# Second block of a two-block layer: norm factors applied behind the products, sums of squares with tokens on partitions

### Which function is being tuned?

```python
def rms_norm(x, g):
    y = x * lax.rsqrt(jnp.mean(x * x, axis=-1, keepdims=True) + EPS)
    return y * g

def second_block(x, ...):
    h = rms_norm(x, mix_norm_g)
    z_a, q, k, v, gate_logits = jnp.split(h @ w_in, splits, axis=-1)
    y_a = chunked_spatial_gating(gelu(z_a), ...)           # u * mixed(rms_norm(v))
    y_b = dilated_mixture_attention(rope(q), rope(k), v)
    gates = sigmoid(gate_logits.reshape(b, s, 2, D))
    merged = gates[:, :, 0] * (y_a @ w_branch_a) + gates[:, :, 1] * (y_b @ w_branch_b)
    x = x + merged @ w_out
    h2 = rms_norm(x, ffn_norm_g)
    a, val = jnp.split(h2 @ w_up, 2, axis=-1)              # 2816 each
    a = causal_depthwise_conv(a, conv_w, conv_b)
    x = x + (gelu(a) * val) @ w_down
    return rms_norm(x, final_norm_g)
```

### What was edited?

The first product of each norm takes `X` times the gains alone: ScalarE rounds `X*gain` for the high part, VectorE subtracts for the low one, chunk by chunk as the chunks arrive. The square of each chunk is a stationary operand, with a moving operand of one or two columns, so the sums collect in PSUM with tokens on partitions (`sums`); root and reciprocal work on 128x8 or 128x4. Four diagonal blocks of the factors and one product with ones spread them to a row (`spread`), and the row multiplies each product as it is taken from PSUM; where tokens lie on partitions the factor is the activation's scale. Rope's sine and cosine tables take up the row. At the output the chunks, scaled with the gains alone, are turned behind each pair of products of the last layer, and the factor is put on at the eviction. The first product after each norm runs over the chunks in the outer loop (`wide`, in the kernel before `lin_wide`).

```diff
-        def lin_wide(key, hh, hl, N, frees, moving):
+        def wide(key, hh, hl, N, frees, moving):
...
-                pe.wait_ge(S["v_lo"], (key, 1))
+                pe.wait_ge(S["v_lo"], (key, 2 * k // s.nk))
...
+                yield k
...
-        for _ in combine(7, (7, 4, 2, 3)):
-            pass
...
-        mm(bank(1), ones[:, :], onesrow[:, :], True, True).then_inc(*S["pe_norm"].tick("weighed"))
-        hold(0, [("a_norm", ("f", "root"))])
-        pe.wait_ge(S["g_norm"], ("f", 7))
-        mm(bank(0), ones[:, :], tba, True, True).then_inc(*S["pe_norm"].tick("f"))
...
+        def sums(name, c, b, w):
+            pe.wait_ge(S["a_norm"], (name, c))
+            n = w.shape[-1]
+            for i in range(4):
+                t = mm(bank(b, i * n, (i + 1) * n), tbv[c % 2][:, i * P:(i + 1) * P], w, c == 0 and i == 0, c == 7)
+            t.then_inc(*S["pe_norm"].tick((name, c)))
+
+        def spread(name, d, ready, frees, b=None):
...
+            mm(bank(b), onesrow[:, 0:P], d, True, True).then_inc(*S["pe_norm"].tick(("row", name)))
+
+        back = combine(7, (7, 4, 2, 3))
+        for _ in range(4):
+            next(back)
+        turn["banks"], turn["n"] = [5, 6], 0
+        hold(1, [("v_norm", "f1")])
+        for k in wide(("u2", 0), H2h, H2l, T, lambda m: [("v_take", (("u2", 0), m))], lambda k: [("v_put", ("f", k))]):
+            sums("f", k, 1, weigh[:, k, :])
+            next(back, None)
...
+        def rows(m, k):
+            if (m, k) == (0, 7):
+                spread("r2", d2, [("v_norm", "d2")], [("a_norm", "r2")])
+                spread("r1", d1, [("v_norm", "d1")], [("v_norm", ("N", 7))], 0)
...
+        def sums3(c, k):
+            if k == 3:
+                sums("x3", c, 7, ones[:, 0:1])
+
+        for n in (1, 2, 3):
+            lin([("wo2", n)], mh, ml, T, lambda m: [("v_take", ("x3", 2 * n + m))],
+                behind=lambda m, k: sums3(2 * n + m - 2, k))
+        sums("x3", 6, 7, ones[:, 0:1])
...
+        for _ in wide(("up", 0, 0), H2h, H2l, T, lambda m: [("v_take", (("up", 0, 0), m))], ready_u):
+            pass
+        sums("x3", 7, 7, ones[:, 0:1])
...
+                    if half and n and k == 5:
+                        squares4(2 * n - 2 + m)      # sums("x4", c), then four transposes of chunk c
+        for c in (6, 7):
+            squares4(c)
...
+        def put_scaled(name, c, ready, gain):                                   # ScalarE
+            act(H2h[:, c, :], Xv[:, c, :], ACT.Copy, scale=gain[:, c:c + 1]).then_inc(*S["a_put"].tick((name, c)))
...
+            act(tbv[c % 2], Xv[:, c, :], ACT.Square).then_inc(*S["a_norm"].tick((name, c)))
...
-            gate(("g0", n), lambda m: [("v_take", (("b0", n - 1), m))] if n else [("v_gmlp", ("mul", 5))])
+                act(sg[:, m, :], sg[:, m, :], ACT.Sigmoid).then_inc(*S["a_take"].tick((("g0", n), m)))
...
-                    act(av[:, m, 2:514], bank(where.get((("up", half, n), m), 0)), ACT.Copy).then_inc(
+            act(ov[:, i, 512:1024], bank(3 + i), ACT.Copy, scale=r34[:, i:i + 1]).then_inc(*S["a_turn"].tick(("half", 1, i)))
+            act(ov[:, i, 0:512], ov[:, i, 0:512], ACT.Copy, scale=r34[:, i:i + 1]).then_inc(*S["a_turn"].tick(("out", i)))
...
+        def left_scaled(name, c, gain):                                         # VectorE
+            v.wait_ge(S["a_put"], (name, c))
+            stt(H2l[:, c, :], Xv[:, c, :], gain[:, c:c + 1], H2h[:, c, :].bitcast(F32), ALU.mult, ALU.subtract).then_inc(
+                *S["v_put"].tick((name, c)))
...
+                tt(ugv[:, 2 * n + m, :], bank(where.get((("u2", n), m), 0)), row, ALU.mult).then_inc(
...
+        tt(cos, cos, row, ALU.mult).then_inc(*S["v_trig"].tick("cos2"))
+        tt(sin, sin, row, ALU.mult).then_inc(*S["v_trig"].tick("sin2"))
...
+                tt(sg[:, m, :], bank(where.get((("g0", n), m), 0)), row, ALU.mult).then_inc(*S["v_take"].tick((("g0", n), m)))
...
+                        tt(sg1[:, c, :], b, row, ALU.mult).then_inc(*S["v_take"].tick((key, m)))
...
+                    tt(zz[:, 2:514], bank(where.get((("up", half, n), m), 0)), row, ALU.mult).then_inc(
...
+                    tt(y, y, row, ALU.mult).then_inc(*S["v_conv"].tick(("row", half, n, m)))
...
-        for c in range(1, 8):                                                   # GpSimd
-            g_.wait_ge(S["a_norm"], ("f", c))
...
-            tt(tba, tba, tbv[c % 2], ALU.add).then_inc(*S["g_norm"].tick(("f", c)))
-        for c in range(0, 8, 2):
-            left("f", c, M2v[:, c, :], H2h[:, c, :], H2l[:, c, :], False)
```

More of the change, by code:

```diff
@@ L263, in emit @@
     hTv = [hT[:, 512 * i:512 * i + 512].rearrange("p (c h j) -> p c h j", c=4, h=2) for i in range(2)]
-    fsq = small[:, 112:120]
+    weigh = vrow[:, 0:16].rearrange("p (c w) -> p c w", w=2)
+    r12, r34 = small[:, 84:92], small[:, 140:144]
+    r1, r2, r2s = r12[:, 0:4], r12[:, 4:8], small[:, 184:188]
+    d1, d2, strided = hT[:, 0:512], acc2[:, :], hT[:, 512:1024]
+    row = tba
     wsq = [[at(f"wsq{i}{h}", 2048, F32R, sq + 4096 * i + 2048 * n) for n, h in enumerate("hl")] for i in range(2)]
@@ L976, in tensor @@
                 gates(pr + 1)
-        for _ in combine(7, (7, 4, 2, 3)):
-            pass
-        hold(1, [("v_norm", "f2")])
-        pe.wait_ge(S["v_weigh"], 7)
-        mm(bank(1), ones[:, :], onesrow[:, :], True, True).then_inc(*S["pe_norm"].tick("weighed"))
-        hold(0, [("a_norm", ("f", "root"))])
-        pe.wait_ge(S["g_norm"], ("f", 7))
-        mm(bank(0), ones[:, :], tba, True, True).then_inc(*S["pe_norm"].tick("f"))
[L989 to L994, removed]
-            else:
-                lin_wide(("u2", n), H2h, H2l, T, frees, ready_f)
+        def sums(name, c, b, w):
[5 more added lines that the diff above has]
+        def spread(name, d, ready, frees, b=None):
+            if b is None:
+                b = take(("row", name), frees)
+            else:
+                where["row", name] = b
+                hold(b, frees)
+            need(ready)
+            mm(bank(b), onesrow[:, 0:P], d, True, True).then_inc(*S["pe_norm"].tick(("row", name)))
[7 more added lines that the diff above has]
+            next(back, None)
+        turn["banks"], turn["n"] = [2, 3, 4, 7, 1, 5, 6], 0
+        def rows(m, k):
+            if (m, k) == (0, 7):
+                spread("r2", d2, [("v_norm", "d2")], [("a_norm", "r2")])
+                spread("r1", d1, [("v_norm", "d1")], [("v_norm", ("N", 7))], 0)
+        for n in (1, 2):
+            lin([("u2", n)], H2h, H2l, T, lambda m: [("v_take", (("u2", n), m))], behind=rows if n == 1 else None)
         b = take("ws", [("v_gmlp", "wsT")])
@@ L1072, in beside2 @@
             for key in fills2:
-                yield from steps([key], H2h, H2l, T, lambda m: [("a_take", (key, m))])
+                yield from steps([key], H2h, H2l, T, lambda m: [("v_take", (key, m))])
         more = beside2()
@@ new lines, in tensor, with row3, squares4, turn_out @@
+        sums("x3", 6, 7, ones[:, 0:1])
+        ready_u = lambda k: [("v_put", ("x3", k))]
+        for _ in wide(("up", 0, 0), H2h, H2l, T, lambda m: [("v_take", (("up", 0, 0), m))], ready_u):
+            pass
+        sums("x3", 7, 7, ones[:, 0:1])
+        def row3(m, k):
+            if (m, k) == (0, 7):
+                spread("r3", d2, [("v_norm", "d3")], [("a_norm", "r3")])
+        def squares4(c):
+            sums("x4", c, 7, ones[:, 0:1])
+            turn_out(c)
+        def turn_out(c):
+            pe.wait_ge(S["a_put"], ("out", c))
+            for i in range(4):
+                if c % 4 == 0:
+                    hold(3 + i, [("v_turn" if i % 2 else "a_turn", ("half", c // 4, i))])
+                t = tr(bank(3 + i, c % 4 * P, (c % 4 + 1) * P), Xv[:, c, i * P:(i + 1) * P], ident)
+                if c % 4 == 3:
+                    t.then_inc(*S["pe_turn"].tick(("out", c // 4, i)))
@@ L1140, in tensor @@
[L1140 to L1149, removed]
+                    lin([("up", half, n)], H2h, H2l, T, lambda m: [("v_take", (("up", half, n), m))])
@@ new lines, in tensor @@
+                lin([("val", half, n)], H2h, H2l, T, lambda m: [("v_take", (("val", half, n), m))],
+                    behind=None if n or half else row3)
+            if half:
+                turn["banks"], turn["n"] = [0, 1, 2], 0
+                hold(7, [("a_norm", ("x4", "root"))])
+            for n in range(4):
+                for m, k in steps([("dn", half, n, 0), ("dn", half, n, 1)], hfhv, hflv, T,
+                                  lambda m: [("v_take", ("x4", half, 2 * n + m))], lambda k: [("v_put", ("hf", half, k))]):
+                    if half and n and k == 5:
+                        squares4(2 * n - 2 + m)
@@ L1555, in scalar @@
                     *S["a_expert"].tick((pr, "y", dh)))
-        for c in range(8):
[L1560 to L1574, removed]
+        def put_scaled(name, c, ready, gain):
+            ac_.wait_ge(S["v_norm"], "gg")
+            for signal, key in ready:
```

(189 more changed lines are left out.)

110 lines of the change are left out of this document (31 added, 79 removed).

### What did one profiled run look like?

One profiled execution on the slowest core, in us unless ns is written; L12 is line 12 of the kernel. 1 busy time (PEld: TensorE's weight loads), 2 busy tenths in 40 slices (PEclk: granted clock), 3 DMA queues, 4 the chain that ended last, 5 costly groups with the idle time before them and its releaser, 6 DMA issues.

```text
span 2102.1 us, 23142 instructions
## 1 busy us (share of the span) xinstructions
PE 1902.3 (90%) x9589; PEld 1376.8 (65%) x9589; DVE 958.4 (46%) x1564; ACT 662.2 (32%) x1147; POOL 105.3 (5%) x85
## 2 busy tenths in 40 slices
PE   6899999899999699999998588999898889999997
PEld 4677777678878344443432168798686668888886
DVE  4787767752542322222221455323544555534544
ACT  4444444342332311110200133222555333323322
POOL 0100000000000000000000110002121200000000
PEclk8899999999999799999999789999899999999998
DMA  9323232242352599999999531352111322243221
GB/s 312 106 78 112 91 111 91 81 164 97 107 194 95 206 410 409 409 409 409 409 409 409 210 107 42 108 166 61 40 60 61 125 74 92 66 132 104 68 83 41
DMA packets 201116, 355.14 MB, mean 169 GB/s; under 512 B 7122, under 2 KB 148530, under 8 KB 200242
## 3 DMA queue, kind: packets, MB, share of 16 engines
q1 hardware_dynamic: 197264, 338.85, 44.7%
q10 hardware_dynamic: 3458, 14.50, 1.9%
q0 software_dynamic: 288, 0.30, 0.1%
HBM read 345.53 MB, written 8.39 MB: 168 GB/s over the span
## 4 chain that ended last, share of the span: by engine, by line
PE 76%; DVE 10%; DMA 5%; ACT 5%; issue 2%; POOL 2%; SPq 0%; DVEq 0%; ACTq 0%
PE ps L470 73%; DMA rx<-in_w_exp_down 3%; PE ps L473 3%; POOL tb L2654 2%; DMA ring<-in_w_exp_up 1%; DMA rx<-in_w_exp_up 1%; DVE small L2063 1%; DVE wsp1l L1800 1%; ACT M L1171 1%; DVE X L1809 1%; DMA md<-in_w_mod 1%; ACT k2h L1171 1%; ACT tb L1171 1%; DVE onesrow L1809 1%; DVE acc L1809 1%
## 5 line engine op out<-in xcount | busy, mean ns | idle before, releaser
L470 PE MATMUL ps<-H,wsq0h 128*128 128x512 f32 x704 | 223.6, 399 | 20.1 <-POOL H L2654 15.9
L470 PE MATMUL ps<-H,wsp0h 128*128 128x512 f32 x576 | 189.8, 409 | 13.9 <-ACT H L1171 8.0
L470 PE MATMUL ps<-rx,XE 128*64 128x512 f32 x752 | 177.2, 601 | 4.4 <-DMA rx<-in_w_exp_up 3.1
L470 PE MATMUL ps<-H,wsq1h 128*128 128x512 f32 x544 | 170.1, 394 | 6.6 <-DVE wsq1l L1800 6.6
L470 PEld LDWEIGHTS ps<-H,wsq0h 128*128 128x128 f32 x704 | 134.9, 193 | 51.0 <-issue 23.0
L1800 DVE TENSOR_TENSOR wsq0l<-ring,wsq0h 128x1024 fp32r<-128x1024 f32 (+2 forms) x72 | 81.1, 1164 | 131.0 <-ACT wsq0h L1171 131.0
L470 PE MATMUL ps<-H,wsq0l 128*128 128x512 f32 x352 | 139.6, 397 | 0.0
L470 PEld LDWEIGHTS ps<-H,wsp0h 128*128 128x128 f32 x576 | 107.5, 194 | 38.0 <-issue 10.4
L470 PE MATMUL ps<-H,wsp1h 128*128 128x512 f32 x336 | 112.1, 416 | 20.8 <-DVE wsp1l L1800 20.8
L470 PEld LDWEIGHTS ps<-H,wsq1h 128*128 128x128 f32 x544 | 102.5, 190 | 29.3 <-issue 8.3
L470 PE MATMUL ps<-H,wsp0l 128*128 128x512 f32 x288 | 115.7, 402 | 0.0
(11 more groups left out here) (349 smaller groups left out, 3576.6 us busy)
## 6 DMA issues: line engine op xcount, KB each, us to landing
rx<-in_w_exp_gate SPq DMA_DIRECT2D x49, 1024.0 KB, 18.4
rx<-in_w_exp_down SPq DMA_DIRECT2D x46, 1024.0 KB, 18.5
rx<-in_w_exp_up SPq DMA_DIRECT2D x45, 1024.0 KB, 18.6
ring<-in_w_in SPq DMA_DIRECT2D x39, 1024.0 KB, 5.7
ring<-in_w_up SPq DMA_DIRECT2D x20, 1024.0 KB, 5.1
ring<-in_w_exp_up SPq DMA_DIRECT2D x19, 1024.0 KB, 18.7
ring<-in_w_mod SPq DMA_DIRECT2D x18, 1024.0 KB, 6.0
ring<-in_w_exp_down SPq DMA_DIRECT2D x18, 1024.0 KB, 18.5
```

The source lines that it names most:

```text
L470: return pe.e.matmul(o, l, r, start=start, stop=stop, skip_group_check=True)
```

### What were the times without the change?

| | before |
|---|---|
| median of 3 runs | 2103.66 us (2101.97 to 2103.87) |
| the profiled execution's own time | 2103.89 us |
| its span in the profile | 2102.1 us |
| mean granted TensorE clock | 0.952 of full |
| TensorE matmuls busy | 1902.3 us (90%) |
| VectorE busy | 958.4 us (46%) |
| ScalarE busy | 662.2 us (32%) |
| GpSimd busy | 105.3 us (5%) |
| chain that ended last | PE 76%, DVE 10%, DMA 5%, ACT 5%, issue 2%, POOL 2% |

### What was predicted before the run?

TensorE was taken to set the time where the change acts, except at three norms, where it waits for element-wise work. Minus 22, minus 3, plus 3 gave 22 us less, about 2081.5 us, range 2073 to 2091.

### Faster or slower?

New time over old: 0.9957, so close to no change.

| | before | after |
|---|---|---|
| median of 5 runs | 2103.66 us (2101.79 to 2104.17) | 2093.67 us (2092.72 to 2095.33) |
| span of the profiled execution | 2102.1 us | 2090.9 us |
| mean granted TensorE clock | 0.952 | 0.962 |

The ratio is 0.9957, 95% interval 0.9942 to 0.9971: 10.0 us faster where 22 us were forecast, and above the predicted range of 2073 to 2091 us.

A forecast was written before the change was run, and what follows sets the result against it.

The forecast's parts named there:

- The head of the second block: Second block's first norm: products start near 1185, 2.7 us per chunk, first slab ends near 1207; net 22 us gained.
- The feed-forward head: Between output projection and first up slab: 10.3 us close, small sums and a spreading product return 7 us; net 3 us.
- The small sums: Feed-forward norm on TensorE: 32 small sums at 0.19 us each, four per chunk, within the 7 us returned.
- The output: Final norm and store: about 12 us remain of 21 us, but six chunks' sums and transposes join the products; net about zero.
- VectorE's added multiplications: Multiplications of 0.7 us by the row, hidden beneath products except in attention's chains and at feed-forward halves' ends; 3 us charged.
- The rival on the other side: Attention's VectorE chains lengthen, small sums cost TensorE twice, head gains only 10 us: near 2109 us; chance of slower 0.03.

### Why was the prediction wrong?

The change made the kernel 10.0 us faster (2103.66 to 2093.67 us, ratio 0.9957, interval 0.9942 to 0.9971), because the norm at the head of the second block no longer stands ahead of its products; 22 us were forecast, and the difference was lost at the head of the feed-forward layer, mostly to two weight splits that stand in the engines' queues behind the new chain of factors: issued ahead of it, they gave 12.0 us back.

- **The head of the second block: right, with some luck in the sum.** Forecast: a start near 1185 us, 2.7 us for each chunk, the first slab's end near 1207 us, 22 us gained on the whole. Measured: a start at 1184.2 us, the slab's end at 1207.4 us, and 20.7 us less up to the end of the `v2` product (87.5 us instead of 108.2). Only two of the eight chunks took 2.7 us: the first two took 4.9 and 3.8 us at a slower clock, the last four 2.2 to 2.3, and the two errors nearly cancel. (Of the eight rounds that the prediction counts before the change, seven hold an add of 1.80 us; the first takes 0.49.) With the other two norms put back as they had been, the kernel took 2077.9 us, 25.0 us less than before. Those 25 us hold a gain from PSUM banks too, 8.5 us when made alone. The 16.5 us that remain are less sharp than the trace's 20.7, since either gain has an interval of some 3 us either way.
- **The feed-forward head: the step that failed.** The prediction said that the 10.3 us between the output projection and the first up slab "close, since seven of eight chunks are ready", and that small sums and a spread row return 7 us. The wait did close. But the stretch from the end of the branch projection to the start of the second up slab grew from 86.8 to 94.7 us (52.8 and 34.0 to 58.5 and 36.2), and the slab behind it took 12.6 us instead of 11.0. It grew although the wait for PSUM banks at its start shrank from 6.2 to 1.2 us. The step looked at the first slab's activations only. TensorE also needs the split weights of the slabs that follow, and those splits stand in program order behind the reciprocal on VectorE and behind the row and two Gelus on ScalarE. Once the first slab had no wait, the second and third had: 3.8 and 5.0 us, each with slow products behind it (24 matmuls in 8.4 us instead of 5.7, granted clock 0.65; 48 in the 12.6 us above). With three lines that issue these two splits ahead of the chain the kernel took 2081.69 us, 12.0 us less, with every other instruction kept; both waits were gone and no other took their place.
- **The small sums: sized right, placed wrongly.** The four sums of a chunk cost TensorE about 0.8 us, as forecast at 0.19 us each. There is luck in that: the 0.19 us was read from the length of a single weight load, and each sum is recorded as two weight loads and two matmuls, with 0.1 us from one matmul to the next. What was not forecast is that the first of them waits, inside the output projection, for `X` on its way back from memory, 2.8 us and slow products behind it. With the splits moved, issuing the sums one tile later closed that wait and took the kernel from 2079.47 to 2071.64 us; the intervals of the two ratios touch, but each of the four runs of the one is faster than each of the other.
- **The banks: not foreseen, and without effect here.** The changed code resets the count that hands out PSUM banks, so that the output projection starts on banks freed earlier. The same reset alone, in the kernel before, gave 2094.43 us, 8.5 us less. In the changed kernel it is worth nothing: with the old banks it took 2090.46 us, because the wait for the banks came back (4.9 us) and the first sum, reached later, no longer waits. An explanation of the 10 us by the banks would fit the number and be wrong.
- **The output: right.** Forecast: net about zero. The tail fell from 20.9 to 10.9 us, and the last down products, which now carry sums and transposes, grew from 60.1 to 69.8 us. Of this growth 1.6 us is the slow start of those products, told next.
- **VectorE's added multiplications: the size near, one of the two places wrong.** 3 us were charged, for the attention's chains and the ends of the feed-forward halves. The mixer's stretch, which holds the attention, changed by -0.4 us. Three other traces of kernels with the changed head show 2 to 3 us more there (367.8 to 369.1 us against 365.8 before), but in slower products: TensorE's waits in that stretch add up to 34 to 36 us in all of them, as before the change. At the end of the second feed-forward half the wait ahead of the last down products grew from 0.9 to 2.1 us, now behind a multiplication by the row. That is nearly all of the 1.3 us by which the feed-forward layer behind its head grew (2.8 us, less 1.5 us of the slow slab above). The first ten products behind that wait took 4.0 us instead of 2.4, so this place cost 2.8 us. That it is near 3 us is partly luck, since the slow products were in no term.
- **The rival on the other side** (the attention's chains lengthen, the sums break the stream at twice their cost, the head gains only 10 us; 2109 us, which the prediction does not add up) didn't come: the mixer's stretch kept its length, a sum cost TensorE what was forecast, and the head gained 20.7 us.

TensorE's clock falls to one of its two levels, 1.2 instead of 2.4 GHz, behind the waits of 3.8, 5.0 and 2.8 us above: granted clock 0.65, 0.88 and 0.70 over the next 8.3, 12.4 and 8.0 us. The 0.65 is a first part at the half level and a rest at the full: up to 1713 us the matmuls start 0.43 us apart, then 0.23. The Trainium skill, "TensorE: Matmul & The Clock Gate", section "What's actually happening", says that the default state is throttled and that activity releases it; this case's trace agrees, with 0.65 behind a wait of 3.8 us and 1.00 in the same products when the wait was taken away.

Left open: whether the feed-forward and output norms, with splits and sums placed well, gain against leaving both as they were. The ratios 0.9861 (0.9841 to 0.9880) with them and 0.9876 (0.9862 to 0.9891) without them overlap.

### What carries over to other kernels?

When a wait of the busiest engine is taken away, list all that its next few work items need, not only the input that came last before: here two weight splits had deadlines that the old wait had hidden, and the new sums brought one for a reload from memory. An engine that is only 46% busy, as VectorE here, can still hold up work when something that waits stands in its program ahead of something that is ready (here VectorE stood idle for 10.7 us with a split ready for 9.0 of them); put the ready piece first. And where buffers are handed out by a running count, an edit elsewhere can shift which one is taken: compare these before a gain is put down to the idea.

### What did the runs show of the hardware?

- A product of a 128x128 stationary tile in float32 with one or two moving columns is recorded as two weight loads and two matmuls: four sums are eight records, 0.95 us from the first to the last, some 0.8 us of the stream.
- Four waits of 2.1 to 5 us on TensorE each cost 1.5 to 2.7 us more in the products behind them (24 matmuls in 8.0 and 8.4 us instead of 5.7, 48 in 12.6 instead of 11.0, ten in 4.0 instead of 2.4). Before the change the 6.2 us wait for the banks was followed by a slab of 48 matmuls in 14.0 us, against 11.2 us in the changed kernel.
- The output store of 2 MB ran at 370 to 390 GB/s from about 2085 us to 2090 us in the kernel after: the evictions end at 2085.5 us, so the store's time, and not theirs, sets the last 5 us.
